# Tables and decay rates earlier, first taps on ScalarE, two gates between the halves of the input projection's last chunks

## The chip, the cores and the metric

The kernel runs on one core of a Trainium2 chip. The metric is the device time of one execution in microseconds (us); three executions of the kernel before were timed, and one more was profiled.

## The reference

Two layers of a hybrid backbone for 256 latent tokens and 256 context tokens, 1024 channels, all in fp32. What each layer computes, cut to what matters here:

```
h    = rms_norm(x, g) * (1 + scale) + shift           # shift, scale from c @ w_mod: "modulation"
proj = h @ w_in                                       # 1024 -> 2304, split in 7 parts
u    = conv31(a_val * sigmoid(a_gate)) + conf_b       # Conformer: 31 taps along the row
ya   = silu(layer_norm(u))
yb   = s_bg * conv3(s_cg * s_x)                       # short convolution: 3 taps
xc   = conv4(c_x) + lru_conv_b                        # LRU convolution: 4 taps, 512 channels
for direction in (forward, backward):
    r = sigmoid(xc @ w_a + b_a);  i = sigmoid(xc @ w_x + b_x)          # gates, 64 x 64 per head
    a = exp(8 * r * log_sigmoid(lam));  mult = sqrt(max(1 - a * a, 0))
    h = scan(a, mult * (i * xc))
yc   = (h_forward + h_backward) * gelu(c_g)
x    = x + gate1 * (head_rms_norm([ya, yb, yc]) @ w_out)
x    = x + gate2 * mlp(modulate(rms_norm(x)))         # layer 0 dense SwiGLU, layer 1 top-2 of 8 experts
```

In layer 1 the context tokens go only through the LRU part, so most tiles are 256 tokens wide there instead of 512.

## The kernel before, in words

Each engine has a program of its own, written out in order; semaphores with named marks (`at("xc", l, t)` is the count at which that step is done) tie them together. Channels lie on the 128 partitions, tokens on the free axis. Every large product is done in three passes of fp32r (high and low parts): `w_hi*h_hi`, `w_hi*h_lo`, `w_lo*h_hi` (`split_mm`, line 774). Weights come in chunks of 1 MB (256 output columns) into a ring of 5 slots (`raw`); ScalarE copies a chunk's high part (`hi`, line 1455), then VectorE subtracts it for the low part (`low`, line 1890), then the slot is free for the next load and TensorE may use the chunk (`take`, line 846). Each split is three chunks ahead of TensorE.

The input projection has nine chunks in the order `WIN_ORDER = [0, 1, 4, 3, 2, 5, 6, 7, 8]`. Chunks 0 and 1 (Conformer value and gate) are computed first, interleaved, while the norm is still being made (`started` in layer 0, `first_products` in layer 1). Chunk n of the order writes PSUM banks 2(n%3) and 2(n%3)+1, one for each half of 128 columns. Chunks 5 and 6 are the LRU's input, 7 and 8 its Gelu gate. In layer 0 a chunk has 48 passes of 512 columns, in layer 1 chunks 4, 3, 2, 7, 8 have 256 columns a pass.

While TensorE goes through the chunks, VectorE's program (line 2127 on) has for each chunk: its low part, then work. That is the 62 Conformer taps of 512 or 256 columns (31 for each of two tiles, `conf_taps`, line 2048), spread by the numbers in `TAPS`; the short convolution's product and taps (lines 2143 to 2163); and the LRU's 16 taps (`lru_taps`, line 2082), which end in the mark `xc`. ScalarE has for each chunk the high part and the copies out of PSUM.

After chunk 8 follow the gates. q = 4d + t counts direction d and tile t. TensorE makes two plain fp32 products for each (lines 990 to 1030) into banks 2(q%2) and 2(q%2)+1, with weights `G`. ScalarE (`gates`, line 1601) makes two Tanh, an Exp with the decay rates `cln`, a Tanh with `clp`, and mostly a Square. VectorE (lines 2173 to 2191) makes of them the gated input and the clipped 1 - a*a. Then ScalarE takes four square roots (a switch of its function table), VectorE scans. The forward direction's four gates come first, then layer-norm statistics of the Conformer part, then the backward four. The tiles lr, li, la, lm of the gates lie over h_hi and h_lo, so the gates must wait for the last product of chunk 8 (line 1609). Between the gates TensorE makes the modulations of the same layer (`modulation`, line 811), whose 16 chunks of weights follow in the same ring.

The small parameters come as rows by 17 DMAs of ScalarE's queue, and are transposed by TensorE (`tables`, line 781) and copied by VectorE (`to_columns`, line 1989): table 0 at the start, tables 1 to 3 in the middle of the last products of `started` (lines 948 to 953). VectorE then halves some of them (`halved`) and computes the decay rates in 21 small steps (`decay_rates`, line 2000) ahead of the second gating; ScalarE gives it one Exp (line 1565).

Of the kernel before, what the change touches and what calls it, by code (L numbers as in the profile page):

```python
# [214 lines left out]
def program(nc, a, out, known, marks):  # L215
# [5 lines left out]
    with ctx:  # L221
# [165 lines left out]
        MOD, STAT = bank[6], bank[7]  # L387

# [59 lines left out]
        def weights(c):  # L448
# [11 lines left out]
            if c[0] == "down":  # L460
# [12 lines left out]
        TAPS = {0: {"half": 2, 1: 8, 4: 13, 3: 11, 2: 13, 5: 4, 7: 11, 8: 0, "gate": 0},  # L473
                1: {"half": 3, 1: 3, 4: 5, 3: 7, 2: 21, 5: 0, 7: 4, 8: 7, "gate": 4}}
        BACK = (5, 6, 2, 3)

        CONF_AT = {0: 1, 1: 3}
        MEAN_AT = {0: 1, 1: 4}

        def mod_rows(l, q):  # L480

            b, half = {(0, 2): (4, 0), (0, 3): (4, 1), (0, 4): (5, 0), (0, 5): (5, 1),
                       (1, 0): (6, 1), (1, 1): (7, 0), (1, 2): (4, 0), (1, 3): (4, 1), (1, 4): (5, 0),
                       (1, 5): (5, 1)}[l, q]
            return bank[b][:, 256 * half:256 * half + 256]

# [283 lines left out]
        def _(pe):  # L770
# [10 lines left out]
            def tables(n):  # L781

                _, rows, _ = TABLES[n]
                return nc.tensor.transpose(STAT[:, P * n:P * n + rows], rows_sb[0:rows, n, :], ident[0:rows, 0:rows])
# [105 lines left out]
            def quarter_rows(c4):  # L890

                pe.wait_ge(dve_done, at("xT", "in", 4 + c4 % 2))
# [22 lines left out]
            def started():  # L915
# [7 lines left out]
                quarter_columns(0)  # L923
                for k in range(KD - 2):
# [19 lines left out]
                for t in range(2):  # L944
# [3 lines left out]
                    if t == 0:  # L948
                        pe.wait_ge(table_in, 16 * sum(len(parts) for parts, _, _ in TABLES[1:]))
                        pe.wait_ge(dve_done, at("t", 0, 1, KD - 1))  # L950
                        for m in range(1, len(TABLES)):
                            i = tables(m)
                        i.then_inc(pe_done, pe_n("tables"))
# [25 lines left out]
            for l in range(2):  # L979
# [7 lines left out]
                for c in WIN_ORDER[2:]:  # L987
                    project(("w_in", l, c), slice(0, T) if c in (5, 6) else ts, None)
                pe.wait_ge(gate_in, 8 * 16 * (l + 1))
                for q in range(8):  # L990
# [3 lines left out]
                    if q < 2:  # L994
                        pe.wait_ge(*evacuated(("w_in", l, WIN_ORDER[6 + q])))
                    else:
                        pe.wait_ge(act_done, at("gate_read", l, q - 2))
                    for w in range(2):
                        i = mm(bank[2 * (q % 2) + w][:, :], G[:, 8 * d + 4 * w + t, :], xc[:, t, :], True, True)
                    i.then_inc(pe_done, pe_n("gate", l, q))  # L1000
                    if (l, q) == (1, 3):
                        modulation(*MIX_MODS[l][0][0])
                    if q == CONF_AT[l]:
                        head_sums(l, ts, HEAD_SUM[0], (2, 3))
                    if q == MEAN_AT[l]:
# [4 lines left out]
                        i.then_inc(pe_done, pe_n("conf_mean", l))  # L1010
                    if (l, q) == (1, 4):
                        modulation(*MIX_MODS[l][0][1], range(2))
                    if (l, q) == (0, 3):
                        modulation(*MIX_MODS[l][0][0])
# [439 lines left out]
        def _(act):  # L1454
# [60 lines left out]
            for l in range(2):  # L1515
                ts = slice(lo[l], T)
                if l == 0:
# [25 lines left out]
                    for c4 in range(QUARTERS):  # L1543
# [5 lines left out]
                        if c4 == 0:  # L1549
                            hi(1)  # L1550
                    hi(2)
# [5 lines left out]
                for t in range(2):  # L1557
# [5 lines left out]
                    if l == t == 0:  # L1563
                        act.wait_ge(dve_done, at("lam_abs"))
                        nc.scalar.activation(lt[:, 0, :], lt[:, 0, :], ACT.Exp, scale=-1.0)\
                            .then_inc(act_done, act_n("lam_exp"))
# [3 lines left out]
                hi(s1 + SPL)  # L1570
                for c in WIN_ORDER[2:]:
# [4 lines left out]
                    for t in range(2):  # L1576
# [10 lines left out]
                        elif c in (7, 8):  # L1587
                            act.wait_ge(dve_done, at("xc", l, 3))
                            i = nc.scalar.activation(
                                cxp[:, 2 * (c - 7) + t, lo[l] // NC:2, 2:2 + 256],  # L1590
                                b[t][:, ts].rearrange("p (s w) -> p s w", w=256), ACT.Gelu_apprx_tanh)
                        else:
                            continue
                        i.then_inc(act_done, act_n(*last))
                    if c == 7:
# [4 lines left out]

                def gates(d, t):
                    q = 4 * d + t
                    act.wait_ge(pe_done, at("gate", l, q))
                    if d == 1:

                        act.wait_ge(dve_done, at("scan", l, 0, t))
                    else:

                        act.wait_ge(pe_done, at("mm", ORD[("w_in", l, WIN_ORDER[-1])]))
                    b = bank[2 * (q % 2):2 * (q % 2) + 2]  # L1610
                    nc.scalar.activation(lr[:, t, :], b[0][:, :], ACT.Tanh, scale=0.5,  # L1611
                                         bias=colv("lru_ba", 8 * l + q)).then_inc(act_done, act_n())
                    nc.scalar.activation(li[:, t, :], b[1][:, :], ACT.Tanh, scale=0.5,
                                         bias=colv("lru_bx", 8 * l + q)).then_inc(act_done, act_n("gate_read", l, q))
                    act.wait_ge(act_done, act_n.n - 1)
                    k = 8 * l + q
# [1059 lines left out]
```

## Time and profile before

| what | us |
| --- | --- |
| median of 3 runs | 1557.04 |
| lowest, highest | 1554.74, 1559.09 |
| the profiled execution | 1560.56 |
| its span in the profile | 1558.8 |
| TensorE busy in it | 1476.8 (95%) |
| VectorE, ScalarE busy | 838.1 (54%), 619.1 (40%) |

The span is counted from the first instruction, and all times of the trace are from there. Layer 0's mixer fills 0 to 250 us, its dense part goes to about 620, layer 1's mixer to about 785, and the experts fill the rest. A busy TensorE is not a TensorE at its peak, since the ends of its products are modelled. In a timeline the second number is the length of the row's whole group of instructions; neighbours overlap by about 0.1 us, so costs are read from start to start. `[3.81 <-PE bank L772]` means that the engine was idle for 3.81 us and that TensorE ended this. Line numbers are those of the kernel before.

### The profile page before, as it was taken

Reading aid. Unit: us, or ns where it says so; the run is one execution under the profiler, and the core shown is the slowest. Engines: PE = TensorE matmul, PEld = TensorE weight load, DVE = VectorE, ACT = ScalarE, POOL = GpSimd, SP = SyncE. Lnnn points to the kernel's source line nnn. Section 1 sums busy time; section 2 is a strip of 40 time slices with the busy share of each in tenths; the row PEclk is TensorE's granted clock in tenths of the full one; section 3 lists DMA queues with packets and bytes.
Section 4 is the critical chain, followed back from the end, with each engine's and each line's share of the span. In section 5 each row is a group of like instructions: output and inputs, shape, how many; then the busy total and the mean of one; then the engine's idle time right before and its main releaser. Section 6 shows DMA issues by size and latency. Waiting matters only on the chain.

```text
span 1558.8 us, 21878 instructions
## 1 busy us (share of the span) xinstructions
PE 1476.8 (95%) x8674; PEld 1041.6 (67%) x8675; DVE 838.1 (54%) x1139; ACT 619.1 (40%) x702; POOL 18.2 (1%) x60
## 2 busy tenths in 40 slices
PE   6999698999999999896989999999999999999996
PEld 4886486788888887883855576565756566555754
DVE  4799944333333333898564554445645555445552
ACT  4426723232122232549253433434443444434442
POOL 2000000000000000000000000000000000000000
PEclk8999999999999999899989999999999999999998
DMA  9734914822543234349069999989999999999992
GB/s 330 228 108 163 350 60 158 216 61 75 135 109 91 74 92 135 109 135 347 6 266 389 341 327 332 342 329 401 385 408 405 404 384 402 408 356 402 384 409 88
DMA packets 214152, 395.47 MB, mean 254 GB/s; under 512 B 12044, under 2 KB 131232, under 8 KB 214048
## 3 DMA queue, kind: packets, MB, share of 16 engines
q1 hardware_dynamic: 213456, 393.80, 70.7%
q8 instruction: 74, 1.21, 0.3%
q10 hardware_dynamic: 592, 0.21, 0.1%
q14 instruction: 30, 0.25, 0.0%
HBM read 392.93 MB, written 1.05 MB: 253 GB/s over the span
## 4 chain that ended last, share of the span: by engine, by line
PE 84%; DVE 6%; ACT 5%; DMA 3%; issue 2%; DVEq 0%; SPq 0%; ACTq 0%
PE bank L772 82%; DMA raw<-in_moe_w 2%; DMA raw<-in_w_mod 1%; PE bank L1301 1%; ACT w_hi L1738 1%; DVE w_lo L2370 1%; DVE tb L1913 1%; ACT la L1617 1%; DVE lr L2222 1%; DVE y L2062 0%; DVE h_lo L1921 0%; ACT lr L1611 0%; PE bank L1246 0%; ACT lm L1659 0%; DVE li L2209 0%
## 5 line engine op out<-in xcount | busy, mean ns | idle before, releaser
L2370 DVE TENSOR_TENSOR w_lo<-raw,w_hi 128x2048 fp32r<-128x2048 f32 x132 | 302.4, 2291 | 266.2 <-ACT w_hi L1738 263.3
L1738 ACT ACTIVATE w_hi<-raw 128x2048 fp32r<-128x2048 f32 x132 | 252.3, 1912 | 406.2 <-PE bank L772 275.4
L772 PE MATMUL bank<-h_hi,w_hi 128*128 128x512 f32 (+1 forms) x768 | 285.7, 372 | 14.1 <-DVE h_lo L1921 12.0
L772 PE MATMUL bank<-h_lo,w_hi 128*128 128x512 f32 (+1 forms) x768 | 282.7, 368 | 0.0
L772 PE MATMUL bank<-h_hi,w_lo 128*128 128x512 f32 (+1 forms) x768 | 282.5, 368 | 0.0
L1464 ACT ACTIVATE w_hi<-raw 128x2048 fp32r<-128x2048 f32 (+1 forms) x64 | 113.7, 1776 | 195.7 <-PE bank L772 192.8
L772 PEld LDWEIGHTS bank<-h_hi,w_hi 128*128 128x128 f32 x768 | 146.7, 191 | 41.1 <-DVE h_lo L1921 13.9
L772 PEld LDWEIGHTS bank<-h_hi,w_lo 128*128 128x128 f32 x768 | 146.7, 191 | 23.8
L772 PEld LDWEIGHTS bank<-h_lo,w_hi 128*128 128x128 f32 x768 | 147.0, 191 | 23.0
L1896 DVE TENSOR_TENSOR w_lo<-raw,w_hi 128x2048 fp32r<-128x2048 f32 (+1 forms) x64 | 135.9, 2123 | 38.6 <-ACT w_hi L1464 38.5
L772 PE MATMUL bank<-w_hi,hc_hi 128*128 128x512 f32 (+1 forms) x384 | 153.6, 400 | 2.9 <-ACT warm L1793 2.9
L772 PE MATMUL bank<-w_lo,hc_hi 128*128 128x512 f32 (+1 forms) x384 | 144.7, 377 | 0.0
L772 PE MATMUL bank<-w_hi,hc_lo 128*128 128x512 f32 (+1 forms) x384 | 144.0, 375 | 0.0
L772 PE MATMUL bank<-raw,hcs 128*64 128x512 f32 (+2 forms) x736 | 116.7, 453 | 0.1
L772 PEld LDWEIGHTS bank<-w_hi,hc_hi 128*128 128x128 f32 x384 | 72.5, 189 | 48.3 <-issue 24.3
L2279 DVE TENSOR_TENSOR sq<-tb,bank 128x512 f32<-128x512 f32 x22 | 15.1, 687 | 125.3 <-ACT tb L1704 125.3
L772 PEld LDWEIGHTS bank<-w_hi,hc_lo 128*128 128x128 f32 x384 | 72.6, 189 | 14.3
L772 PEld LDWEIGHTS bank<-w_lo,hc_hi 128*128 128x128 f32 x384 | 72.7, 189 | 10.5
L772 PEld LDWEIGHTS bank<-raw,hcs 128*64 128x64 f32 x736 | 43.6, 137 | 48.8 <-issue 43.3
L1704 ACT ACTIVATE tb<-bank 128x512 f32<-128x512 f32 x22 | 13.1, 597 | 155.5 <-PE bank L772 155.5
L772 PE MATMUL bank<-w_hi,hd_hi 128*128 128x512 f32 x176 | 72.6, 412 | 0.0
L772 PE MATMUL bank<-w_lo,hd_hi 128*128 128x512 f32 x176 | 69.3, 394 | 0.0
(323 smaller groups left out, 1795.7 us busy)
## 6 DMA issues: line engine op xcount, KB each, us to landing
raw<-in_moe_w SPq DMA_DIRECT2D x220, 1024.0 KB, 9.4
raw<-in_w_mod SPq DMA_DIRECT2D x48, 1024.0 KB, 8.6
raw_x<-in_moe_w SPq DMA_DIRECT2D x44, 1024.0 KB, 9.4
raw<-in_ffn_w SPq DMA_DIRECT2D x44, 512.0 KB, 5.4
raw<-in_w_in SPq DMA_DIRECT2D x18, 1024.0 KB, 5.7
raw<-in_ffn_w SPq DMA_DIRECT2D x16, 704.0 KB, 4.8
raw<-in_w_out SPq DMA_DIRECT2D x8, 1024.0 KB, 5.5
x_in<-in_ctx SPq DMA_DIRECT2D x1, 1024.0 KB, 5.0
```

Of the source, the lines that this page charges most:

```text
L772: return nc.tensor.matmul(dst, lhsT, rhs, start=first, stop=last)
L1301: i = nc.tensor.transpose(bank[TURN_BANK][:, P * t:P * t + P], hid[:, p % 2, P * t:P * t + P], ident[:, :])
L1464: nc.scalar.activation(w_hi[:, s % SPL, 0:n], raw[:, POS[c] % RAW, 0:n], ACT.Copy)\
L1617: nc.scalar.activation(la[:, t, :], lr[:, t, :], ACT.Exp, scale=cln[:, k:k + 1], bias=cln[:, k:k + 1]).then_inc(act_done, act_n())
L1704: nc.scalar.activation(tb[:, i11 % 2, :], bank[2 * (s % 3)][:, :], ACT.Silu)\
L1738: nc.scalar.activation(w_hi[:, j % SPL, :], raw[:, E_SLOT[j], :], ACT.Copy)\
L1896: V.tensor_tensor(w_lo[:, s % SPL, 0:n], raw[:, POS[SPLIT[s]] % RAW, 0:n], w_hi[:, s % SPL, 0:n].bitcast(F32), ALU.subtract).then_inc(dve_ ...
L1913: i = V.scalar_tensor_tensor(tb[:, d % 2, tok(s)], xT[:, d, tok(s)], amp[:, l, w - 1, d, s:s + 1], STAT[:, tok(s)], ALU.mult, ALU.mult)
L2222: V.tensor_tensor_scan(lr[:, t, tok(s)][:, ::-1], la[:, t, tok(s)][:, ::-1], li[:, t, tok(s)][:, ::-1], lr[:, t, 0:1] if s else 0.0, ALU.m ...
L2279: V.tensor_tensor(sq[:, i11 % 2, :], tb[:, i11 % 2, :], bank[2 * (s0 % 3) + 1][:, :], ALU.mult)\
L2370: V.tensor_tensor(w_lo[:, j % SPL, :], raw[:, E_SLOT[j], :], w_hi[:, j % SPL, :].bitcast(F32), ALU.subtract).then_inc(dve_done, dve_n(name ...
```

## The change

1. Tables 1 to 3 are transposed right after the first modulation columns, into bank 4; their copies, the halvings and the Exp follow there, and the decay rates a quarter later. The third quarter's product waits for the copies.
2. ScalarE makes the first tap of the second Conformer tile, those of the short convolution and those of the LRU's four tiles.
3. The LRU's first two tiles are tapped in chunk 5's work in layer 0 too; `TAPS` is spread anew.
4. Chunks 7 and 8 are computed half by half. Gate 0 stands between the halves of chunk 7, gate 1 (in banks 6 and 7) between those of chunk 8. Their results go to other tiles (tb, sx, y), and ScalarE and VectorE handle them within chunks 7 and 8. The Gelu of chunk 7 moves behind gate 1's activations and stands ahead of the last chunk's high part.
5. The layer-norm mean comes after gate 2 (layer 0) or gate 3 (layer 1), the first modulation after it, and in both layers ScalarE squares for the variance ahead of the four roots.

```diff
-        TAPS = {0: {"half": 2, 1: 8, 4: 13, 3: 11, 2: 13, 5: 4, 7: 11, 8: 0, "gate": 0},
-                1: {"half": 3, 1: 3, 4: 5, 3: 7, 2: 21, 5: 0, 7: 4, 8: 7, "gate": 4}}
+        TAPS = {0: {"half": 2, 1: 11, 4: 13, 3: 16, 2: 16, 5: 4, 7: 0, 8: 0, "gate": 0},
+                1: {"half": 3, 1: 3, 4: 5, 3: 9, 2: 21, 5: 2, 7: 9, 8: 10, "gate": 0}}
-        CONF_AT = {0: 1, 1: 3}
-        MEAN_AT = {0: 1, 1: 4}
+        CONF_AT = {0: 2, 1: 3}
+        MEAN_AT = {0: 2, 1: 3}
+        def gate_bank(q, w):
+            return bank[6 + w] if q == 1 else bank[2 * (q % 2) + w]
+        def lru(d, t):
+            if d == 0 and t < 2:
+                return tb[:, t, :], sx[:, t, :], y[:, 6 + t, :], y[:, 4 + t, :]
+            return lr[:, t, :], li[:, t, :], la[:, t, :], lm[:, t, :]
...
                 quarter_columns(0)
+                pe.wait_ge(table_in, 16 * sum(len(parts) for parts, _, _ in TABLES[1:]))
+                for m in range(1, len(TABLES)):
+                    i = tables(m)
+                i.then_inc(pe_done, pe_n("tables"))
...
+                for q, c in enumerate(WIN_ORDER[7:]):
+                    w, banks = take(("w_in", l, c))
+                    for t in range(2):
+                        for kk in range(KD):
+                            o = 256 * kk + P * t
+                            i = split_mm(banks[t][:, ts], (w[0][:, o:o + P], w[1][:, o:o + P]),
+                                         (h_hi[:, kk, ts], h_lo[:, kk, ts]), kk == 0, kk == KD - 1)
+                        if t:
+                            i.then_inc(pe_done, pe_n("mm", ORD["w_in", l, c]))
+                        elif q == 0:
+                            pe.wait_ge(dve_done, at("xc", l, 0))
+                            pe.wait_ge(*evacuated(("w_in", l, WIN_ORDER[6])))
+                            gate(0)
+                        else:
+                            pe.wait_ge(dve_done, at("xc", l, 1))
+                            pe.wait_ge(dve_done, at("t", l, 1, KD - 1))
+                            gate(1)
+                for q in range(2, 8):
...
@@ ScalarE @@
+                    if c == 7:
+                        act.wait_ge(dve_done, at("clp"))
+                        gates(0, 0)
+                    if c == 8:
+                        gates(0, 1)
+                        gelu(7)
                     act.wait_ge(pe_done, at("mm", s))
                     hi(s + SPL)
+                    if c == 8:
+                        gelu(8)
...
+                    if c in (5, 6):
+                        act.wait_ge(act_done, act_n.n)
+                        for t in (2 * (c - 5), 2 * (c - 5) + 1):
+                            nc.scalar.activation(xc[:, t, :].rearrange("p (s w) -> p s w", s=2), cxp[:, t, :, 0:256],
+                                                 ACT.Identity, scale=colv("lru_conv_w", 16 * l + t),
+                                                 bias=colv("lru_conv_b", 4 * l + t))\
+                                .then_inc(act_done, act_n("lru_tap", l, t))
...
-                    if l == d == 0:
+                    if d == 0:
                         conf_squares()
                     for t in range(4):
...
@@ VectorE @@
                         if c4 == 0:
                             low(1)
+                            dve.wait_ge(pe_done, at("tables"))
...
+                            halved()
+                        if c4 == 1:
+                            decay_rates()
...
                     if c in (7, 8):
                         conf_taps(budget[c])
+                        gated_input(0, c - 7)
...
-                        if l == 1:
-                            dve.wait_ge(act_done, at("evac", s0))
-                            lru_taps(range(2))
+                        lru_taps(range(2))
                     elif c == 6:
-                        dve.wait_ge(act_done, at("evac", s0))
-                        lru_taps(range(4) if l == 0 else range(2, 4))
+                        lru_taps(range(2, 4))
```

`gated_input` is VectorE's work for one gate, as in lines 2177 to 2189; gates 0 and 1 have the square of the decay on VectorE in both layers.

## Rows read from the trace of the kernel before

**Rows 1.** The page, part 4: the chain that ended last, shares of the span by engine.

```profile
PE 84%; DVE 6%; ACT 5%; DMA 3%; issue 2%; DVEq 0%; SPq 0%; ACTq 0%
```

**Rows 2.** The chain in order of time, layer 0: start us, us, what.

```profile
24.34 31.55 PE bank L772 x204
...
56.14 78.91 PE bank L772 x348
...
188.81 54.77 PE bank L772 x392
```

**Rows 3.** The same chain, layer 1: start of its output projection.

```profile
748.51 27.44 PE bank L772 x296
```

**Rows 4.** Timeline of PE, start of layer 0: start us, us, engine, line, form, count [idle before].

```profile
55.73 0.41 PE L784 MATMUL bank<-ident,rows_sb 84*128 84x84 f32 x3
```

**Rows 5.** Timeline of DVE, layer 0.

```profile
40.33 0.23 DVE L1954 TENSOR_TENSOR modT<-bank,PT 128x4 f32<-128x4 f32 x2 [3.81 <-PE bank L772]
...
62.51 0.17 DVE L2003 TENSOR_SCALAR lt<-lt 128x16 f32<-128x16 f32 x1
...
66.71 0.68 DVE L2069 SCALAR_TENSOR_TENSOR vp<-sq,tb 128x512 f32<-128x512 f32 x1
...
67.75 2.29 DVE L1896 TENSOR_TENSOR w_lo<-raw,w_hi 128x2048 fp32r<-128x2048 f32 x1
...
77.38 8.71 DVE L2062 SCALAR_TENSOR_TENSOR y<-vp,PT,y 128x512 f32<-128x512 f32 x13
...
88.20 1.41 DVE L2143 TENSOR_TENSOR sp__83<-bank,sx 128x256 f32<-128x256 f32 x4
...
110.89 3.25 DVE L2158 SCALAR_TENSOR_TENSOR sx<-sp__83,PT,sx 128x256 f32<-128x256 f32 x8
...
114.17 1.23 DVE L2163 TENSOR_TENSOR y<-y,sx 128x1024 f32<-128x1024 f32 x1
...
122.00 8.04 DVE L2092 SCALAR_TENSOR_TENSOR xc<-cxp,PT,xc 128x512 f32<-128x512 f32 x12
```

**Rows 6.** Timeline of ACT, layer 0.

```profile
113.40 1.92 ACT L1464 ACTIVATE w_hi<-raw 128x2048 fp32r<-128x2048 f32 x1 [7.99 <-PE bank L772]
...
137.93 0.69 ACT L1611 ACTIVATE lr<-bank,PT 128x512 f32<-128x512 f32 x1
...
141.94 0.67 ACT L1611 ACTIVATE lr<-bank,PT 128x512 f32<-128x512 f32 x1
...
149.59 1.16 ACT L1651 ACTIVATE sq<-y 128x512 f32<-128x512 f32 x2
...
155.92 0.67 ACT L1611 ACTIVATE lr<-bank,PT 128x512 f32<-128x512 f32 x1
```

**Rows 7.** Timeline of PE, gates and modulation of layer 0.

```profile
134.88 3.60 PE L772 MATMUL bank<-xc,G 128*128 128x512 f32 x8
...
157.23 1.07 PE L772 MATMUL bank<-raw,cc 128*32 128x256 f32 x16 [1.23 <-DMA raw<-in_w_mod]
```

**Rows 8.** Stretches: us, busy us (count) of PE, PEld, DVE, ACT, POOL, PEclk, DMA, GB/s.

```profile
248.00:250.00 2.00, 0.78 (x2) 0.72 (x3) 1.71 (x6) 2.00 (x4) 0.00 (x0) 0.69 0.00 0
...
252.00:254.00 2.00, 2.00 (x10) 1.65 (x9) 2.00 (x3) 0.76 (x2) 0.00 (x0) 0.95 0.00 0
...
704.00:706.00 2.00, 1.26 (x3) 0.68 (x4) 2.00 (x6) 2.00 (x5) 0.00 (x0) 1.00 0.59 240
```

**Rows 9.** Timeline of DVE, layer 1.

```profile
700.70 2.85 DVE L2062 SCALAR_TENSOR_TENSOR y<-vp,PT,y 128x256 f32<-128x256 f32 x7
...
703.48 0.69 DVE L2183 SCALAR_TENSOR_TENSOR lm<-lm,lr 128x512 f32<-128x512 f32 x1
...
715.06 0.68 DVE L2209 TENSOR_TENSOR li<-lm,li 128x512 f32<-128x512 f32 x1
```

**Rows 10.** Timeline of ACT, layer 1.

```profile
712.70 1.28 ACT L1659 ACT_TABLE_LOAD   x1
...
718.97 0.67 ACT L1611 ACTIVATE lr<-bank,PT 128x512 f32<-128x512 f32 x1
```

More of the change, by code:

```diff
@@ L1550, in _ @@
                             hi(1)
+                            act.wait_ge(dve_done, at("lam_abs"))
+                            nc.scalar.activation(lt[:, 0, :], lt[:, 0, :], ACT.Exp, scale=-1.0)\
+                                .then_inc(act_done, act_n("lam_exp"))
                     hi(2)
@@ L1570, in _, with gates @@
                 hi(s1 + SPL)
+                def gates(d, t):
+                    q = 4 * d + t
+                    act.wait_ge(pe_done, at("gate", l, q))
+                    if d == 1:
+                        act.wait_ge(dve_done, at("scan", l, 0, t))
+                    elif t < 2:
+                        act.wait_ge(dve_done, at("sx_read", l))
+                    else:
+                        act.wait_ge(pe_done, at("mm", ORD[("w_in", l, WIN_ORDER[-1])]))
+                    r_, i_, a_, m_ = lru(d, t)
+                    nc.scalar.activation(r_, gate_bank(q, 0)[:, :], ACT.Tanh, scale=0.5,
+                                         bias=colv("lru_ba", 8 * l + q)).then_inc(act_done, act_n())
+                    nc.scalar.activation(i_, gate_bank(q, 1)[:, :], ACT.Tanh, scale=0.5,
+                                         bias=colv("lru_bx", 8 * l + q)).then_inc(act_done, act_n("gate_read", l, q))
+                    act.wait_ge(act_done, act_n.n - 1)
+                    k = 8 * l + q
+                    nc.scalar.activation(a_, r_, ACT.Exp, scale=cln[:, k:k + 1],
+                                         bias=cln[:, k:k + 1]).then_inc(act_done, act_n())
+                    nc.scalar.activation(r_, r_, ACT.Tanh, scale=clp[:, k:k + 1],
+                                         bias=clp[:, k:k + 1]).then_inc(act_done, act_n("decay", l, q))
+                    if d == 0 and (l == 0 or t < 2):
+                        return
+                    act.wait_ge(act_done, act_n.n - 1)
+                    nc.scalar.activation(m_, a_, ACT.Square).then_inc(act_done, act_n("a2", l, q))
@@ new lines, in gelu @@
+                def gelu(c):
+                    act.wait_ge(dve_done, at("xc", l, 3))
+                    s = ORD[("w_in", l, c)]
+                    for t in range(2):
+                        nc.scalar.activation(cxp[:, 2 * (c - 7) + t, lo[l] // NC:2, 2:2 + 256],
+                                             bank[2 * (s % 3) + t][:, ts].rearrange("p (s w) -> p s w", w=256),
+                                             ACT.Gelu_apprx_tanh)\
+                            .then_inc(act_done, act_n(*(("evac", s) if t else ())))
@@ L1571, in _ @@
+                act.wait_ge(dve_done, at("gated", l, 1))
+                nc.scalar.activation(y[:, 1, ts].rearrange("p (r w) -> p r w", w=GRID), vp[:, 1, conf_rows(l), 0:GRID],
+                                     ACT.Identity, scale=colv("conf_w", 62 * l + 1), bias=colv("conf_b", 2 * l + 1))\
+                    .then_inc(act_done, act_n("conf_tap", l))
                 for c in WIN_ORDER[2:]:
@@ L1594, in _ @@
                         i.then_inc(act_done, act_n(*last))
+                    if c == 2:
+                        act.wait_ge(dve_done, at("evac", ORD[("w_in", l, 3)]))
+                        for t in range(2):
+                            for s_ in streams[l]:
+                                nc.scalar.activation(sx[:, t, tok(s_)], padded_s(t, s_, 0), ACT.Copy,
+                                                     scale=colv("sconv_w", 6 * l + t))\
+                                    .then_inc(act_done, act_n(*(("sconv_tap", l) if (t, s_) == (1, 1) else ())))
+                    if c in (5, 6):
[5 more added lines that the diff above has]
+                                .then_inc(act_done, act_n("lru_tap", l, t))
                     if c == 7:
@@ L1599, in _ @@
                                 .then_inc(act_done, act_n("head_sq", l, i8))
[L1601 to L1616, printed above, removed]
-                    nc.scalar.activation(la[:, t, :], lr[:, t, :], ACT.Exp, scale=cln[:, k:k + 1],
-                                         bias=cln[:, k:k + 1]).then_inc(act_done, act_n())
-                    nc.scalar.activation(lr[:, t, :], lr[:, t, :], ACT.Tanh, scale=clp[:, k:k + 1],
-                                         bias=clp[:, k:k + 1]).then_inc(act_done, act_n("decay", l, q))
-                    if l == d == 0:
-                        return
-                    act.wait_ge(act_done, act_n.n - 1)
-                    nc.scalar.activation(lm[:, t, :], la[:, t, :], ACT.Square).then_inc(act_done, act_n("a2", l, q))
                 def head_square(i8, *ready):
@@ L2148, in _ @@
                     elif c == 5:
-                        for k in range(SCONV_K):
+                        dve.wait_ge(act_done, at("sconv_tap", l))
+                        for k in range(1, SCONV_K):
                             for t in range(2):
```

128 lines of the change are left out of this document (56 added, 72 removed).

## The prediction

> **What bounds the kernel now.** I read the chain that ended last first, then the same chain in order of time for the two stretches that the change touches, then the queues of VectorE (DVE) and ScalarE (ACT) there, and last the granted clock. TensorE (PE) carries 84% of the chain [rows 1]. In layer 0 the input projection is one unbroken piece of PE from 56.14 to 135.05 us. From 135.05 to 188.81, where PE starts the output projection, the chain runs over ACT and at its end DVE: gates, decays, scans, head norms. Then it is PE again for 54.77 us [rows 2]. Layer 1 has the same shape and its output projection starts at 748.51 [rows 3]. So the change is worth (a) what it adds to PE before the end of chunk 8, the projection's last, and (b) what it saves on ACT and DVE after it. A shift of either output projection moves all that follows, since PE or the expert stream behind it has no slack to absorb it.
>
> **Start of layer 0.** The three table transposes leave PE's stream at 55.7 us, where they cost the 0.17 us to the next product [rows 4], and go to 19.0 us, where PE waits for DVE until 24.34 [rows 2]. The rows are loaded by then: DMAs issued some microseconds earlier from the same queue had been read at 8.9, and the last was issued at 8.04. The copies and halvings that follow them on DVE (some 1.4 us) and the Exp on ACT lie in waits that are longer, until PE's next columns at 32.5 and 30.8. The decay chain takes 66.71 - 62.51 = 4.2 us [rows 5] and stands now in a wait of 3.81 us that ends at 40.33, so the modulation of that quarter comes 0.5 us late. PE runs unbroken from 24.34 to 55.90 [rows 2], with DVE ahead of it, so this costs 0 (0.5 if that lead were gone). Gain here: 0.2 us.
>
> **DVE's queue in layer 0, and the gate that waits for it.** This is the step on which most depends. PE's new order is: first half of chunk 7, gate 0, second half, first half of chunk 8, gate 1, second half. Gate 0 waits for xc of tile 0, the last LRU tap. Behind that wait on PE stands everything. I add up DVE's queue from the split of chunk 4 on, for it has no idle time there.
> Start: before, 67.75 [rows 5]. The decay chain goes (-4.2). Copies and Exp no longer stand ahead, but the split before the chain still follows ACT's, which waits for the end of chunk 0 on PE: an estimate of -1.0, between -0.2 (PE's own shift) and -1.4 (the copies). So 62.55.
> Work until xc of tile 0: 4 splits more and this one, each 2.21 us from start to start, 11.05; 10 + 13 + 16 + 16 + 4 = 59 Conformer taps (the new numbers, less the tap that ACT makes) at 8.62/13 = 0.663 each, 39.1; the gating product 1.3; 8 taps of the short convolution 3.3 (the first 4 are ACT's now); its product 1.15; 5 LRU taps at 0.67, 3.35 [rows 5]. Sum 59.3; with 0.4 of waits for ACT's splits xc of tile 0 is there at 62.55 + 59.7 = 122.2.
> PE: ACT's split at 113.40 marks the end of chunk 6, and chunks follow at 10.88 us. With 0.2 off, chunk 7 begins at 112.95 and its first half ends after 5.44 us, at 118.4. So PE stands still for 3.8 to 3.9 us. It had not waited at all here.
> The gates themselves: 8 passes in 3.60 us, 0.43 apart [rows 7], so 1.72 a gate, 3.44 for two. Before they came after chunk 8, where PE was not on the path.
> Clock: PE full, then idle. After such an end at 243.5 the granted clock was at half from 248.8 to 252.2 (0.69 and 0.95 are means over 2 us), though PE worked briefly between; in a gap of 2.5 us at 702.2 to 704.7 it stayed at 1.00 [rows 8]. A gap of 3.9 lies between the two. Bounds: 0, or half of the 3.4 us at the lower level (1.2 instead of 2.4 GHz), 1.7. I take 1.7: of the two rows the one at 248.8 had some work of PE in its gap and fell all the same, and my gap has none.
> End of chunk 8 on PE: 135.05 - 0.2 + 3.9 + 3.44 + 1.7 = 143.9 (+8.85).
>
> **What ACT saves after chunk 8, layer 0.** Before: end of chunk 8 to the first gate 2.85, four gates from 137.93 to 149.59, of which the first holds a table load, and each further one takes 2.55 (141.94 to 144.49) [rows 6]. After: two gates in that place, 2.85 + 6.56 = 9.4 instead of 14.55, so -5.15. Gate 0's and 1's activations lie in ACT's idle time of 8 us a chunk. But ACT's squares for the layer norm, which started the moment the gates ended, now wait for DVE: the split 2.2, the gated input of tile 1 2.3, that of tile 2, then the mean's subtraction; it gets to that 0.6 us after ACT. From the squares on to the first backward gate it is 155.92 - 149.59 = 6.33 as before. So 8.85 - 5.15 + 0.6 = +4.3 at the backward gates, and from there to 188.81 the order is unchanged: **+4.3 us**.
> DMA: the modulation weights are asked for some 4 us later, as their slots come free later; the one wait for them was 1.23 us long [rows 7], before a gate that ACT takes 3.8 us after. It moves with the rest and costs nothing.
>
> **Layer 1.** Halves are 2.88 us. xc of tile 0 is there at 685.1, before the first half ends (687.7), and the evacuation of chunk 6 ends at 687.9: a wait of 0.2. So chunk 8 ends 3.44 + 0.2 = 3.65 late, at 700.05.
> ACT: behind gate 1 (697.4) stand 2.5 for its activations, 1.28 for the Gelu table, 0.5 for the first Gelu, then the split of the 12th chunk at 701.75, 1.7 after PE would allow it; two gates from 704.2 end at 711.8, before 712.55 [rows 10]. By ACT alone 0.75 is gained.
> DVE: that split ends on ACT at 703.6. DVE then has 2.21 for its own, 10 taps at 0.397 (2.78/7), the gated input of tile 1 with a square of its own (0.75 + 1.54), those of tiles 2 and 3 (1.54 each, 703.48 to 705.02), the subtraction 0.67: 703.7 + 2.2 + 3.95 + 2.3 + 3.1 + 0.67 = 715.9, against 715.06 [rows 9]. And the order on ACT is turned: the squares (which need the subtraction) come before the load and the four roots, which before began at 712.70, ahead of it. First subtraction 715.6; squares to 716.45; load 1.28; roots 2.19: 719.9. Before, the backward gates began at 718.97, 1.74 after the root of the variance was called for; now 719.9 + 1.74 = 721.6: **+2.6 us**. The modulation that now follows the mean starts at 711 instead of 706.6 and holds back gate 4 to 716.3, which ACT wants at 721.6. Its later loads move by 5 us into a stretch in which PE waits 8.8 us for ACT. Cost 0, and 1 us at most if that cover goes.
> Here a rule of the skill can be weighed. The load row shows 1.28 us, and the next activation starts 1.29 after it [rows 10]. The Trainium skill (ScalarE: Activation LUTs, What ACT_TABLE_LOAD costs) has a drain of about 1.38 us on top, 2.66 in all. By that page the sum would be about 9.1 us (C below). The trace does not show the drain.
>
> **Sum.** Layer 0 +4.3 (the 0.2 is in it), layer 1 +2.6: +6.9 us. The profiled execution took 1560.56 us (span 1558.8), so 1567.5. The median of the timed runs is 1557.04, 3.5 below the profiled one; on that scale 1564.0.
>
> **Rivals.**
> A, the clock stays at 2.4 GHz through the gap: 6.9 - 1.7 = +5.2, 1562.2. For it speaks the gap of 2.5 us without a fall, against it 248.8.
> B, not slower: DVE is in time. If DVE reaches xc of tile 0 before 118.4, by 3.9 us of my queue's 59.7 (6%), there is no gap and no fall: layer 0 is -0.2 + 3.44 - 5.15 + 0.6 = -1.3; if DVE in layer 1 also keeps ahead of ACT, -0.75. Sum -2.0, 1555.0. Against it: the queue's terms are rows, and it has no idle time to give. It decides at 118.4 us on PE.
> C, ACT loses as much again as the load's 1.28 us at a switch. In layer 0 gate 1's activations, load and first Gelu (2.55 + 1.28 + 1.07 = 4.9) fit into the second half of chunk 8 (5.44, by 0.5) and would then push the last split by 0.8; in layer 1 by 1.3. +9.0, 1566.0. Against it stands the start 1.29 after the load. The drain that the Trainium skill's page has would be of this kind.
> D, the two early gates give their whole worth: 2 x 2.55 and 2 x 3.07 off ACT, less the 6.9 us of PE, -4.3 and the 0.2: 1552.5. For this DVE would have to be off the path in both layers, and it is full in both.
> E, the tables land late or the early Exp holds ACT: PE would wait past 24.34 for them. They would have to be 10 us later than the early ones; cost 1 to 3 us, under 1562.
>
> **How the numbers follow.** Main case 0.37, A 0.20, B 0.24, C 0.06, D 0.08, E 0.05. This kernel's measurement tells 0.3% (4.7 us) from no change: faster below 1552.3, slower above 1561.7. Faster: half of D and a part of B, 0.11. Slower: nearly all of the main case and C, two thirds of A, 0.53. Same: 0.36. Main case alone: 1561 to 1567. The range takes in B and C's lower part and leaves out a tail at each side: 1553.5 to 1568.
>
> **What would show it.** In the changed profile: a wait of PE of some 4 us on DVE's xc at about 118, in the first half of chunk 7 of layer 0, and 0.50 of clock behind it; chunk 8's split on ACT at 144 and 700; ACT's squares of the layer norm waiting for DVE's subtraction in both layers; backward gates at 160.2 and at 725.9 (721.6 and layer 0's shift); output projections at 193.1 and 755.4. Wrong if PE has no wait in chunk 7, if DVE's taps end earlier than 118, or if the backward gates of layer 1 follow those of layer 0 by 563.05 us or less, as now (I expect 565.7).

## The result and the profile after

The changed kernel takes 1567.91 us (median of 4 runs, 1566.48 to 1568.87), the kernel before in the same series 1557.19 (1554.74 to 1559.09): a ratio of 1.0068, with a 95% interval of 1.0054 to 1.0083. It is slower by 10.7 us, where I had forecast 6.9. The profiled execution took 1568.13 us (span 1566.4), that of before 1560.56 (span 1558.8).

The page, part 4, of the kernel after, beside [rows 1]: VectorE gained two points of the chain.

```profile
PE 84%; DVE 8%; ACT 4%; issue 2%; DMA 1%; DVEq 0%; ACTq 0%
```

The chain in order of time, layer 0, of the kernel after (start us, us, what):

```profile
113.47 1.23 DVE y L2241
114.69 2.65 DVE y L2135 x4
117.35 3.32 DVE xc L2164 x5
120.71 22.90 PE bank L783 x80
```

Before, PE's piece went unbroken from 56.14 to 135.05 [rows 2]. Now the chain runs for a while over DVE's queue and comes back to PE at 120.71. The timeline of PE there (start us, us, engine, line, form, count, [idle before]):

```profile
116.59 0.39 PE L783 MATMUL bank<-h_hi,w_lo 128*128 128x512 f32 x1
120.71 3.78 PE L783 MATMUL bank<-xc,G 128*128 128x512 f32 x4 [3.74 <-DVE xc L2164]
123.51 1.42 PE L783 MATMUL bank<-h_hi,w_hi 128*128 128x512 f32 x1
```

This is the predicted wait of gate 0 for the LRU's last tap of tile 0. The stretches around it (us, busy us of PE, PEld, DVE, ACT, POOL, granted clock, DMA share, GB/s) show the clock at half from about 119.7, while PE stood still, to about 126.5, long after it worked again:

```profile
118.00:120.00 2.00, 0.00 (x0) 0.00 (x0) 2.00 (x5) 0.00 (x0) 0.00 (x0) 0.92 0.00 0
120.00:122.00 2.00, 1.29 (x2) 0.77 (x3) 2.00 (x3) 0.00 (x0) 0.00 (x0) 0.50 0.00 0
...
124.00:126.00 2.00, 2.00 (x5) 1.33 (x4) 2.00 (x4) 1.42 (x3) 0.00 (x0) 0.50 0.70 135
126.00:128.00 2.00, 2.00 (x9) 1.65 (x8) 1.50 (x3) 1.25 (x2) 0.00 (x0) 0.87 0.94 385
```

ScalarE's timeline of layer 0, which answers to [rows 6]: splits behind chunks 6 and 8, the squares, which wait for DVE, and the first backward gate.

```profile
111.66 1.92 ACT L1494 ACTIVATE w_hi<-raw 128x2048 fp32r<-128x2048 f32 x1 [6.43 <-PE bank L783]
...
143.72 1.91 ACT L1494 ACTIVATE w_hi<-raw 128x2048 fp32r<-128x2048 f32 x1 [0.50 <-PE bank L783]
...
153.61 1.23 ACT L1715 ACTIVATE sq<-y 128x512 f32<-128x512 f32 x2 [0.46 <-DVE y L2259]
...
160.02 0.67 ACT L1614 ACTIVATE lr<-bank,PT 128x512 f32<-128x512 f32 x1
```

Layer 1, ScalarE, beside [rows 10]: the split behind chunk 6, then the squares, the variance's root, the first backward gate.

```profile
688.98 1.92 ACT L1494 ACTIVATE w_hi<-raw 128x2048 fp32r<-128x2048 f32 x1 [6.43 <-PE bank L783]
...
719.98 0.75 ACT L1715 ACTIVATE sq<-y 128x256 f32<-128x256 f32 x2 [3.93 <-DVE y L2259]
...
726.08 0.31 ACT L1729 ACTIVATE rs<-bank,eps 128x64 f32<-128x64 f32 x1 [1.85 <-PE bank L783]
...
727.82 0.67 ACT L1614 ACTIVATE lr<-bank,PT 128x512 f32<-128x512 f32 x1
```

And PE in the same stretch:

```profile
714.41 2.04 PE L783 MATMUL bank<-y,ones_d 128*128 128x256 f32 x4 [5.84 <-DVE y L2135]
716.38 5.63 PE L783 MATMUL bank<-raw,cc 128*32 128x256 f32 x64
721.95 1.98 PE L783 MATMUL bank<-xc,G 128*128 128x512 f32 x4
723.86 1.93 PE L783 MATMUL bank<-raw,cc 128*32 128x256 f32 x32
725.61 0.41 PE L783 MATMUL bank<-sq,ones_d 128*32 128x64 f32 x16
```

PE waits 5.84 us for the mean of the Conformer part. Behind it stand 64 passes of the modulation, gate 4 and 32 passes more, and only then the variance (`sq,ones_d`), for which ACT has by then waited 1.85 us.

**Two distances that carry the rest.** I measure each kernel's trace by D0 and D1: from ScalarE's split behind chunk 6 to its first backward gate, in layer 0 and in layer 1. Before: D0 = 155.92 - 113.40 = 42.52 [rows 6], and D1 = 718.97 - 684.96 = 34.01 (the split of layer 1 behind chunk 6 starts at 684.96 in the trace of before). After: D0 = 48.36, D1 = 38.84. That is +5.84 and +4.83, together +10.67: the whole of the 10.7 us between the medians. The output projections start 4.08 and 8.92 us later, which is less than the two sums, because chunk 6 of layer 0 ended 1.74 us earlier in this trace. The medians don't show that gain (below). For the same reason the spans of the two profiled executions differ by only 7.6 us; besides, the stretch from layer 1's first backward gate to the end took 1.25 us less in the trace of after. Over the ten traces of this case that last stretch takes 836.3 to 840.4 us, so single spans can't be compared to the microsecond, and I compare distances and medians.

### The profile page after: what moved, and what is told of

Read it like the earlier page. It is cut to its first block, busy times and chain, and to the rows that moved or that the text cites. A ratio compares the mean times of both kernels' runs of the same rounds, so it can differ in the third digit from the quotient of the medians.

```text
span 1566.4 us, 21882 instructions
## 1 busy us (share of the span) xinstructions
PE 1482.7 (95%) x8674; PEld 1045.2 (67%) x8675; DVE 834.0 (53%) x1125; ACT 629.0 (40%) x716; POOL 18.2 (1%) x60
## 4 chain that ended last, share of the span: by engine, by line
PE 84%; DVE 8%; ACT 4%; issue 2%; DMA 1%; DVEq 0%; ACTq 0%
PE bank L783 82%; DVE y L2135 3%; DVE w_lo L1958 1%; PE bank L1331 1%; DMA raw<-in_moe_w 1%; DVE tb L1975 1%; DVE lr L2286 1%; ACT w_hi L1494 0%; DVE h_lo L1983 0%; DMA rows_sb<-in_b_mod 0%; PE bank L1276 0%; ACT la L1620 0%; PE bank L808 0%; ACT lr L1614 0%; ACT lm L1627 0%
## 5 line engine op out<-in xcount | busy, mean ns | idle before, releaser
L783 PEld LDWEIGHTS bank<-w_lo,hc_hi 128*128 128x128 f32 x384 | 73.0, 190 | 10.6
```

Source lines behind the costliest of these rows:

```text
L783: return nc.tensor.matmul(dst, lhsT, rhs, start=first, stop=last)
```

## The experiments

All are variants of the changed kernel, except two that start from the kernel before. Each was timed in five rounds against the kernel before, in two series: the kernels with the taps moved, the gaps filled, the roots and modulation first, and part 1 alone in the first (before: 1557.41 us), the other four in the second (1557.34). The changed kernel was not timed again in them. Where a time is set against its 1567.91 us, from the series of the result (before: 1557.19), the medians of before, 0.2 us apart, are what ties the series together.

### Layer 0: the wait at gate 0

The first experiment takes the cause away: DVE's queue ahead of the LRU taps is made shorter by ten Conformer taps, which are made behind chunk 7's split instead.

```
-        TAPS = {0: {..., 2: 16, 5: 4, 7: 0, 8: 0, "gate": 0},
+        TAPS = {0: {..., 2: 10, 5: 0, 7: 10, 8: 0, "gate": 0},
```

> The changed kernel with ten of layer 0's Conformer taps (six of chunk 2's work, four of chunk 5's) moved to chunk 7's work. My theory: gate 0 waits for VectorE's queue, and the wait (3.74 us) brings a fall of the clock that costs PE 2.9 us more. Ten taps of 0.66 us bring xc of tile 0 from 120.7 to about 114.1, before the first half of chunk 7 ends (116.9), and the moved taps fit into VectorE's waits of 5.6 and 8.1 us in chunks 7 and 8. So no wait, no fall: 6.6 us less than the changed kernel, about 1561.3, still some 4 above the kernel before. Rival: the gate waits for something else that comes just as late (the evacuation of chunk 6, ScalarE), or the moved taps only make the layer-norm mean late by as much: then 1566 to 1568.

Measured: 1560.35 us (1559.47 to 1563.05), ratio 1.0023 (1.0014 to 1.0032), 7.6 us below the changed kernel's median. Its timeline of DVE shows the taps of tiles 0 and 1 started at 111.37 (117.26 in the changed kernel), gate 0 in PE's timeline no longer waits, and the stretches around it have PE busy throughout and the clock at full:

```profile
111.37 4.06 DVE L2164 SCALAR_TENSOR_TENSOR xc<-cxp,PT,xc 128x512 f32<-128x512 f32 x6
```

```profile
117.55 1.88 PE L783 MATMUL bank<-xc,G 128*128 128x512 f32 x4
```

```profile
118.00:120.00 2.00, 2.00 (x8) 1.15 (x7) 2.00 (x4) 0.49 (x1) 0.00 (x0) 1.00 0.57 121
120.00:122.00 2.00, 2.00 (x10) 1.66 (x9) 1.61 (x3) 2.00 (x4) 0.00 (x0) 1.00 0.96 391
```

ScalarE's splits behind chunks 6 and 8 lie 25.29 us apart (before 21.76, changed 32.06):

```profile
112.39 1.92 ACT L1494 ACTIVATE w_hi<-raw 128x2048 fp32r<-128x2048 f32 x1 [6.44 <-PE bank L783]
...
137.68 1.91 ACT L1494 ACTIVATE w_hi<-raw 128x2048 fp32r<-128x2048 f32 x1 [0.50 <-PE bank L783]
...
153.98 0.67 ACT L1614 ACTIVATE lr<-bank,PT 128x512 f32<-128x512 f32 x1
```

So the two gates alone cost PE 3.53 us and the wait with its clock 6.77. D0 is 41.59, by 0.93 shorter than before. The order of DVE's taps made all of layer 0's loss.

The second experiment keeps the wait and fills it: 14 products on data that is there, into a bank nobody reads then, ahead of gate 0 in layer 0 and ahead of the mean in layer 1.

```
+                            if l == 0:
+                                pe.wait_ge(dve_done, at("t", l, 1, KD - 1))
+                                for n in range(14):
+                                    mm(STAT[:, :], w[0][:, P * n:P * n + P], h_hi[:, n % KD, :], True, True)
...
+                        if l == 1:
+                            pe.wait_ge(act_done, at("gate_read", l, 1))
+                            for n in range(14):
+                                mm(STAT[:, 0:256], G[:, n % 16, :], xc[:, n % 4, 0:256], True, True)
```

> The changed kernel with 14 passes of no use for PE in each of its two gaps: ahead of gate 0 in layer 0 (512 columns fp32r, 3.2 us, in a gap of 3.74) and ahead of the mean in layer 1 (256 columns fp32, 6 us, in a gap of 5.84). Theory: the gaps stay, but the granted clock stays at 1.00, so 2.9 us are saved in layer 0 and the 1.9 us that ScalarE waits for the variance in layer 1: about 4.8 less than the changed kernel, 1563. Rival: the passes after the gap are slow for another reason than the clock, or the clock falls all the same: 1567 to 1569.

Measured: 1563.49 us (1560.11 to 1565.51), ratio 1.0037 (1.0023 to 1.005), 4.4 below the changed kernel. PE's timeline has the filler and then gate 0 at the same 120.8 as in the changed kernel, now at full speed (1.98 us where the gate had taken 3.78):

```profile
116.89 3.33 PE L783 MATMUL bank<-h_hi,w_hi 128*128 128x512 f32 x14
120.79 1.98 PE L783 MATMUL bank<-xc,G 128*128 128x512 f32 x4 [0.57 <-DVE xc L2172]
```

D0 is 157.32 - 111.73 = 45.59 and D1 721.82 - 684.95 = 36.87: 2.77 and 1.97 less than in the changed kernel. This is the clock's price by itself, 4.7 us in the trace and 4.4 in the medians. What is left of layer 0's wait, 45.59 - 41.59 = 4.0, is the standstill (3.74 in the changed kernel's row). In layer 1 nothing is left of what the modulation behind the mean had cost, though it still stands there: the root of the variance starts at 720.10 without a wait.

### Layer 1: the order of the roots, and the modulation behind the mean

In the next kernel layer 1's modulation stands ahead of the mean in PE's queue again, and ScalarE takes the four square roots ahead of the squares, as before the change.

```
+                    if (l, q) == (1, 3):
+                        pe.wait_ge(*evacuated(("w_in", l, WIN_ORDER[-1])))
+                        modulation(*MIX_MODS[l][0][0])
...
-                    if q == 3:
+                    if (l, q) == (0, 3):
...
-                    if d == 0:
+                    if l == d == 0:
                         conf_squares()
...
+                        if l == 1:
+                            conf_squares()
```

> The changed kernel with layer 1's order between the gates as it was in the kernel before: the first modulation right after gate 3, ahead of the layer-norm mean, and ScalarE's four roots ahead of its squares. Theory: the modulation behind the late mean costs 1.9 us (ScalarE waits for the variance until 726.1) and squares ahead of roots 2 to 3 us, so the backward gates of layer 1 begin at about 723 instead of 727.8: 4 to 5 us less than the changed kernel, about 1563.3. Rival: VectorE, which comes to its subtraction at 719.5 in any order, sets the time: then 1566 to 1568.

Measured: 1562.53 us (1561.7 to 1564.06), ratio 1.0031 (1.0019 to 1.0043), 5.4 below the changed kernel. D1 is 721.24 - 687.16 = 34.08, that of before. ScalarE's timeline, where 3.93 us of waiting have gone:

```profile
714.24 1.28 ACT L1726 ACT_TABLE_LOAD   x1
715.53 1.15 ACT L1726 ACTIVATE y<-y 128x512 f32<-128x512 f32 x2
716.59 0.62 ACT L1726 ACTIVATE lm<-lm 128x512 f32<-128x512 f32 x1
717.82 0.63 ACT L1726 ACTIVATE lm<-lm 128x512 f32<-128x512 f32 x1 [0.61 <-DVE lm L2195]
718.36 0.71 ACT L1718 ACTIVATE sq<-y 128x256 f32<-128x256 f32 x2
```

With the first edit of these alone, the modulation ahead of the mean:

> The changed kernel with one step put back: in layer 1 the modulation stands ahead of the mean in PE's queue, not behind it. PE then works on it from about 709 to 713 while it would wait for DVE, and behind the mean comes gate 4 at once. If the modulation behind the mean cost what the trace shows (64 passes at 5.63 instead of 3.66 us, and gate 4 and the variance held behind them, the variance's root waiting 1.85), this gives 1.9 of layer 1's 4.8 us: 1566. Rival, the wait for DVE's mean alone sets the end and the modulation is beside it: 1567.9, no change.

Measured: 1566.16 us (1563.9 to 1567.81), ratio 1.0051 (1.0038 to 1.0064). This is 1.75 below the changed kernel's median; the two intervals overlap, so by time alone it is not told apart. The trace does it: D1 is 726.83 - 689.97 = 36.86, 1.98 less, PE waits 2.01 us for the mean where it had waited 5.84, and the 64 passes take 3.66 us, not 5.63. The granted clock is at 1.00 from 704 to 720 us. D1 is the same to 0.01 us as in the kernel with the gaps filled (36.87), where the modulation still stands behind the mean. So the place in the queue costs nothing at full clock; it costs through the longer gap and the fall of the clock in it.

```profile
709.50 3.66 PE L783 MATMUL bank<-raw,cc 128*32 128x256 f32 x64 [0.30 <-ACT cxp L1636]
712.98 0.41 PE L783 MATMUL bank<-sq,head 128*32 128x64 f32 x16
715.40 1.10 PE L783 MATMUL bank<-y,ones_d 128*128 128x256 f32 x4 [2.01 <-DVE y L2138]
```

The remaining 36.86 - 34.08 = 2.78 belongs to the roots that wait behind the squares.

### The other parts, and everything mended

The kernel before with part 1 of the change alone (the tables, halvings, the Exp and the decay rates early):

```
+                pe.wait_ge(table_in, 16 * sum(len(parts) for parts, _, _ in TABLES[1:]))
+                for m in range(1, len(TABLES)):
+                    i = tables(m)
...
-                    if t == 0:
-                        pe.wait_ge(table_in, 16 * sum(len(parts) for parts, _, _ in TABLES[1:]))
...
+                        if c4 == 1:
+                            decay_rates()
```

> The kernel before with part 1 of the change alone: tables, halvings, Exp and decay rates early. Theory from my prediction: 0.2 us less. The trace of the changed kernel shows 1.7 less at chunk 6, because the granted clock came back at 27.5 us and not at 30.3. If that goes with the three transposes at 18.8 us, 1.7 us less than before (1555.4); if it is chance, the mean over the runs is within 1 us of before (1556.2 to 1557.2). Rival: an added wait there costs 1 to 3 us.

Measured: 1558.29 us (1554.96 to 1560.26), ratio 0.9999 (0.999 to 1.0008); D0 and D1 are 42.53 and 33.99, as before. Its split behind chunk 6 is at 112.03. All nine kernels that have part 1 show it at 111.7 to 112.7, against 113.40 in the one trace of before. The granted clock tells the two apart (stretch 30 to 32 us, first the kernel before, then the changed one): it came back to full at about 30.3 in one and by 28 in the other.

```profile
30.00:32.00 2.00, 2.00 (x16) 1.05 (x9) 0.00 (x0) 0.60 (x1) 0.00 (x0) 0.92 1.07 344
```

```profile
30.00:32.00 2.00, 2.00 (x14) 1.81 (x14) 0.82 (x5) 0.00 (x0) 0.00 (x0) 1.00 1.08 346
```

Over the nine kernels, whose programs are the same up to there, that moment varies from 27.4 to 29.6 us, and the profiled execution of before took 3.4 us more than the median of its series. So an unlucky trace of before is the likelier reading; whether part 1 brings some of it stays open. The timed runs allow at most 1.6 us of gain.

The kernel before with the tables early and ScalarE's first taps (parts 1 to 3), all gates behind chunk 8:

```
-        for k in range(LRU_K):            # DVE: 4 LRU taps a tile
+        for k in range(1, LRU_K):         # DVE: 3, ScalarE makes the first
...
         TAPS = {0: {as in the changed kernel},
-                1: {..., 7: 9, 8: 10, "gate": 0}}
+                1: {..., 7: 7, 8: 6, "gate": 3}}
```

> The kernel before with the tables early and with ScalarE's first taps, all gates behind chunk 8 as before: the early gates alone are left out. If the two early gates made the loss, as my sum has it (3.7 + 3.44 + the clock's 2.9 of layer 0's 8.6, less 5.15 of ACT), this is the time before, 1557 us, down to 1555 where DVE's relief shows: in layer 0 ACT sets the end after chunk 8 and gains nothing. Rival, the first taps on ACT delay its splits and evacuations of the projection: chunk 8's split later than 133.8 by some microseconds, 1559 to 1561.

Measured: 1556.05 us (1554.37 to 1558.74), ratio 0.9994 (0.9985 to 1.0003). D0 is 42.51 and D1 718.16 - 684.17 = 33.99. ScalarE makes those taps in idle time, and DVE's relief is not on the path.

The changed kernel with both losses mended, by the edits of the first kernel (taps) and of the third (roots and modulation) together:

> The changed kernel with both shift of taps in layer 0 (six Conformer taps behind chunk 2 and four behind chunk 5 go to chunk 7's place) and, in layer 1, the four roots ahead of the squares and the modulation ahead of the mean. If the two losses are independent, the effects of the two separate runs add: 1567.9 - 7.6 - 5.4 = 1555 us, a ratio of 0.998 to 1.000 to the kernel before, backward gates of layer 0 at about 154 and of layer 1 some 561 later. This is the balance of the early gates themselves once nothing else is hurt. Rival, the worth of the early gates is larger but hidden behind something that both runs still had (DVE ahead of the squares): then 1552 or less. Rival, what was gained is lost again at the experts' stream: 1560 as in the run with the taps alone.

Measured: 1557.59 us (1555.6 to 1558.65), ratio 0.9998 (0.9989 to 1.0007), not the 1555 that I expected. D0 is 41.59, D1 717.58 - 683.50 = 34.08. I had added two gains, 7.6 and 5.4, each measured on the changed kernel. In the traces both hold a part that isn't their own edit's: in the kernel with the taps moved D1 was 37.38 and not 38.84 although nothing of layer 1 was touched, and in the one with the roots first D0 was 47.14 and not 48.36. Both are the clock, of whose low stretch PE worked a smaller part in those two traces (last section). The mended kernel's own distances say -0.86 to before, inside its interval.

The same, with DVE's taps in layer 1 moved into its waits for splits:

```
-                1: {..., 5: 2, 7: 9, 8: 10, "gate": 0}}
+                1: {..., 5: 2, 6: 3, 7: 11, 8: 5, "gate": 0}}
...
                         lru_taps(range(2, 4))
+                        conf_taps(budget.get(c, 0))
```

> As the kernel with both losses mended, and in layer 1 three Conformer taps more behind chunk 6 and two more behind chunk 7, five fewer behind the last split, so that DVE uses the 3.8 us in which it waits for splits. By the trace ACT, not DVE, sets the end there once the roots stand first (squares follow the roots within 0.7 us), so at most 0.7 us are gained: 1554 to 1555. Rival, DVE's ten taps behind the last split still set the end: 2.0 us less, 1553.

Measured: 1557.11 us (1553.94 to 1559.24), ratio 0.9996 (0.9988 to 1.0005). D1 is 715.94 - 682.59 = 33.35, the 0.7 us less that the trace had offered, and ScalarE has no wait left between the gates and the squares. The timed runs can't tell a gain of that size. No version beats the kernel before by an amount that can be told.

All of it in one table (D0 and D1 from the traces, their sum against before, and the median against that of before in the same series):

| kernel | D0 | D1 | sum | median |
| --- | --- | --- | --- | --- |
| before | 42.52 | 34.01 | 0 | 0 |
| changed | 48.36 | 38.84 | +10.7 | +10.7 |
| taps moved, layer 0 | 41.59 | 37.38 | +2.4 | +2.9 |
| gaps filled | 45.59 | 36.87 | +5.9 | +6.1 |
| roots and modulation first, layer 1 | 47.14 | 34.08 | +4.7 | +5.1 |
| modulation first alone | 48.51 | 36.86 | +8.8 | +8.8 |
| part 1 alone | 42.53 | 33.99 | 0.0 | +0.9 |
| parts 1 to 3 | 42.51 | 33.99 | 0.0 | -1.3 |
| both mended | 41.59 | 34.08 | -0.9 | +0.3 |
| mended, taps spread | 41.59 | 33.35 | -1.6 | -0.2 |

The two distances account for every median to within 1.4 us, so within what single traces vary by, no third place is needed.

## Why the prediction was right, and where it was short

The forecast was slower, by 6.9 us, 1564.0; it is 1567.91, inside the range (to 1568.0) by 0.09 us. That it lies inside is luck: two of the four executions took 1568.13 and 1568.87, and my sum is 3.8 us short. The two largest causes, the wait at gate 0 and the turned order in layer 1, are the ones I had. Step by step:

- **DVE's queue and the wait.** I had xc of tile 0 at 122.2 and PE's gap at 3.8 to 3.9. With layer 0's start 1.5 us earlier in this trace than I had it, that is 120.7, and PE went on at 120.71 after 3.74. The wait is 3.73 or 3.74 in all three traces that have it. This step carried the forecast and held; without the wait the loss of layer 0 is gone.
- **The gates in PE's stream.** 3.44 forecast, 3.53 measured between the splits with the taps moved.
- **The clock.** A mis-sized term: 1.7 forecast, 2.77 to 3.03 measured (32.06 from split to split, less 29.29 with the gap filled, 111.73 to 141.02; or 6.77 less the wait's 3.74). I took half of a low stretch of 3.4 us. Here the clock was at half for about 6.8 us, of which PE worked some 5.8: it fell while PE still stood and stayed low for 5.8 us after PE was back. The kernel with the roots first, the same in layer 0, lost 1.6 there (47.14 - 41.59 less the 4.0 of standstill), so both sizes occur; its rows stand below.
- **ScalarE's saving and the squares' wait for DVE.** -5.15 + 0.6 = -4.55 forecast; from the split behind chunk 8 to the backward gate 20.76 before and 16.30 now, -4.46. (The -5.15 is two gates of 2.55 and should read -5.10.) Layer 0 without its start: 4.5 forecast, 5.84 measured, and the clock is the difference.
- **Layer 1, PE and DVE.** In the time of before (4.02 less) chunk 8's split was at 701.98 (forecast 701.75), the squares began behind DVE's first subtraction at 715.96 (715.6), the roots done at 720.2 (719.9). With the modulation ahead, D1 is +2.85, against my +2.6.
- **The modulation that now follows the mean: "Cost 0, and 1 us at most if that cover goes."** This step failed. I asked only whether gate 4 would be late. In PE's queue the variance stands behind the modulation, gate 4 and 32 passes more, and ScalarE's next step needs it. The mean, which PE now waits 5.84 us for, lets the clock fall as well, which I had asked only of layer 0. Measured: 1.98 by the trace of the experiment. The fall is what makes it: with the gap filled and the modulation left behind the mean, D1 is 36.87, with the modulation ahead of it 36.86. At full clock my cost of 0 would have held. In the kernel with only layer 0's taps moved, where PE worked 3.1 us at the lower clock after the same gap and not 6.0, the root waited 0.40 instead of 1.85.
- **Start of layer 0.** 0.2 forecast; no gain can be told in time, though the split was 1.74 earlier in the one trace.

The first backward gates start at 160.02 and 727.82 us (I had 160.2 and 725.9), 567.80 apart where I expected 565.7. That the first is so close is luck too: this trace started 1.5 us earlier than I had it, and the clock took 1.3 more.

Sum: 6.9 + 1.3 (layer 0) + 2.2 (layer 1) + 0.2 (start) = 10.6, measured 10.7.

The rivals: A (no fall) is refuted by the rows of the clock. C (the table switch costs twice) too, see below. B decided at 118.4 us on PE, as said: with DVE in time there, layer 0 gives -0.93 (I had -1.3), and with layer 1 mended as well the whole is -0.9 in the trace and +0.3 in time, which is less than the 2.0 that I gave it and can't be told from nothing. D (the early gates give their whole worth, 1552.5) is refuted by the mended kernel and the one without early gates: 1557.59 and 1556.05, two medians that can't be told apart. E did not show: PE's first product after the modulation columns starts at 24.26 (before 24.34).

## What to carry to other kernels

A piece moved forward in a queue is only worth what its input allows: add up the queue of the engine that makes the input, to the tenth of a microsecond, before moving the piece, since every wait stands in front of everything behind it. Price a new gap of TensorE twice, once for the gap and once for the lower clock after it (here 3.7 us of gap and 1.6 to 3.0 of clock), or fill it. And for a step that is put behind a wait, list all that follows it in the queue until the next thing another engine asks for, and price that list at the lower clock if the wait is long enough for a fall: here it cost nothing at full clock and 1.98 us with the fall.

## What the runs showed of the hardware

The clock after a gap is not one price. After the same 5.84 us of waiting for the mean, the 64 passes of the modulation took 5.63 us in the changed kernel and 4.17 in the one with layer 0's taps moved, at 3.66 without the fall. The low stretch was about 6.8 us long in both. What differed is when it began: in that second kernel at about 704.9, 2.1 us after PE stopped (708.66 - 5.84 = 702.82), so that it ended at about 711.7 and PE worked in it for 3.1 us:

```profile
708.66 2.04 PE L783 MATMUL bank<-y,ones_d 128*128 128x256 f32 x4 [5.84 <-DVE y L2135]
710.63 4.17 PE L783 MATMUL bank<-raw,cc 128*32 128x256 f32 x64
```

```profile
704.00:706.00 2.00, 0.00 (x0) 0.00 (x0) 2.00 (x5) 1.99 (x3) 0.00 (x0) 0.72 0.23 37
...
710.00:712.00 2.00, 2.00 (x18) 0.72 (x20) 2.00 (x5) 0.29 (x1) 0.00 (x0) 0.57 0.00 0
712.00:714.00 2.00, 2.00 (x44) 1.09 (x40) 2.00 (x5) 0.00 (x0) 0.00 (x0) 1.00 0.32 57
```

In the changed kernel it began at about 713.6, 5.0 us after PE stopped (714.41 - 5.84 = 708.57), and ended at about 720.4, 6.0 us after PE went on:

```profile
712.00:714.00 2.00, 0.00 (x0) 0.00 (x0) 2.00 (x6) 2.00 (x4) 0.00 (x0) 0.90 0.90 330
...
718.00:720.00 2.00, 2.00 (x24) 0.99 (x20) 2.00 (x6) 0.02 (x1) 0.00 (x0) 0.50 0.40 49
720.00:722.00 2.00, 2.00 (x37) 0.86 (x25) 0.28 (x1) 1.98 (x3) 0.00 (x0) 0.89 0.86 324
```

In layer 0 it varied too. In the kernel with the roots first PE waited 3.73 us at gate 0, as in the changed one, but the clock was at half only from about 121.4 to 124.8, 3.4 us where the changed kernel had 6.8:

```profile
120.00:122.00 2.00, 0.35 (x1) 0.35 (x2) 2.00 (x4) 0.00 (x0) 0.00 (x0) 0.86 0.00 0
122.00:124.00 2.00, 2.00 (x3) 0.82 (x3) 2.00 (x2) 0.00 (x0) 0.00 (x0) 0.50 0.00 0
124.00:126.00 2.00, 2.00 (x7) 1.12 (x6) 2.00 (x4) 0.71 (x2) 0.00 (x0) 0.79 0.34 45
```

What decides when the fall begins and how long it lasts was not tried, so a gap is costed as a range. Products with no use, in the gap, kept the clock at 1.00 in both layers. What followed came hardly later: gate 0 at 120.79 against 120.71, the mean 25.68 us behind the split after chunk 6 against 25.43.

A switch of ScalarE's table took its load's 1.28 us and nothing more: the activation before it starts at 147.06 and takes 0.70, the load starts at 147.78, and the next activation 1.29 later.

```profile
147.06 0.70 ACT L1616 ACTIVATE li<-bank,PT 128x512 f32<-128x512 f32 x1
147.78 1.28 ACT L1620 ACT_TABLE_LOAD   x1
149.07 0.81 ACT L1620 ACTIVATE la<-lr,cln 128x512 f32<-128x512 f32 x1
```

Before, the activation behind the load at 712.70 [rows 10] started as soon:

```profile
713.99 2.19 ACT L1659 ACTIVATE lm<-lm 128x512 f32<-128x512 f32 x4
```

The Trainium skill (ScalarE: Activation LUTs, What ACT_TABLE_LOAD costs) has a drain of about 1.38 us on top of the load. The load's 1.28 us agree with the page; the drain shows in no trace of this case, neither here nor before, and the measurement decides.
